# Hybrid attention and mLSTM layer: other steps for the side work of the attention loop, another order in the tail

## Chip, cores and metric

The kernel runs on the 8 cores of one Trainium2 chip. Each core computes one of the 8 samples, with no exchange between cores. The metric is the time on the device of the slowest core. Three runs of the kernel before took 657.91, 658.56 and 701.04 us, median 658.56.

## What is computed

One layer over 2048 latent tokens of width 1024, with 256 context tokens. A projection feeds two head groups, attention (8 heads) and an mLSTM, whose outputs are gated, joined and projected, and added to the scaled input before a LayerNorm. The parts that matter here:

```python
def one_block(args):                      # attention, latent queries, 2304 keys
    qn_i, qr_i = args
    s = jnp.einsum('bqhd,bkhd->bhqk', qn_i, kn) + jnp.einsum('bqhr,bkr->bhqk', qr_i, kr)
    p = jax.nn.softmax(s.astype(jnp.float32) * scale, axis=-1).astype(v.dtype)
    return jnp.einsum('bhqk,bkhd->bqhd', p, v)
...
hb = jax.nn.sigmoid(o_m) * h_cell.transpose(0, 2, 1, 3).reshape(b, t, W_B).astype(o_m.dtype)
hb = layer_norm(hb.reshape(b, t, H_B, DH_B)).reshape(b, t, W_B) * mh_g + skip * xc
y_a = att * jax.nn.silu(z_a)
y_b = hb * jax.nn.silu(z_m)
y = jnp.concatenate([y_a, y_b], axis=-1) @ w_out
...
h_new = layer_norm(ALPHA * h + gate * y) * ln_g + ln_b
```

Here `h` is the LayerNorm of the input `x`.

## The kernel before

The program first makes the projections and the mLSTM (0 to some 318 us of the profiled execution). The change touches only what follows: the attention stage and its tail.

**Pairs and steps.** The attention stage has 16 *pairs* P, one for each of four blocks of 512 queries and each of four pairs of heads. A pair has 18 *steps* r, nine for each of its two heads, and each step takes two tiles of 128 keys. Step g = 18 P + r consists of a score (two matmuls of 512 columns, L1554) into one of two PSUM pairs, an exponential of 128x1024 on ScalarE (L1625), and, two steps later on TensorE, the product of those probabilities with V (eight matmuls of 65 columns, L1572). The score of step g waits for the exponential of step g - 2. ScalarE does nothing but exponentials in the loop. After each nine steps VectorE normalises the sums and multiplies the gate in (`end`, L1705 and L1710).

**Side work.** All other work of the stage is put into the gaps by one list `steps`, written out by a loop over g. Every engine walks the same list in order and executes its own part of each entry, so the order within an engine is that of the list; semaphores join the engines. The entries are:

- `aux`: work of TensorE in a bank of its own that VectorE then empties. Kinds: `k` and `v`, projections of keys and values for the next pair of heads (pairs 0 to 2 only); `qn` and `qr`, the two parts of the next pair's queries; `y`, transposes of the pair's attention output; `mix`, transposes of a normalised mLSTM tile, which VectorE scales and adds (L1696) and GpSimd multiplies by a gate (L1435). Two banks alternate while P < 4, one is used after that. An `aux` matmul waits until the one before it in the same bank has been emptied.
- `mix1`, `mixs`, `mix3` on GpSimd and `mix2`, `mix4` on VectorE: the mLSTM tile of this pair. mix1 multiplies by the output gate (L1411, L1414), mix2 takes statistics (L1718, L1722), mix3 makes the reciprocal root (L1427, L1429), mix4 normalises into `xh` (four tensor_scalar of 128 columns, L1730), mixs makes the skip term (four operations, L1419).
- `scale` and `row` on GpSimd: `wout` times the gate (pairs 1 to 3), a bias row times a constant (pair 3).
- `res1` and `res2` on GpSimd, the residual of one tile of 128 tokens in two halves: two tensor_scalar (L1450) and two multiplies (L1454), then two adds (L1459). From pair 3 on for tiles 0 to 11; in pairs 8 to 15, at step 15, also one of the two parts for tiles 12 to 15.
- `op`: one output matmul of 512 columns (L1580) for a tile of 128 tokens; eight form one half of the tile's output in one PSUM bank, from pair 4 on. The first (k = 4) waits until VectorE has emptied the bank by `oadd` (L1747), which adds it to the residual.
- `ostat`, `odev`, `ofin` on VectorE and `ors` on GpSimd: LayerNorm of the finished tile, from pair 5 on. odev (L1758) and ofin (L1765) are two scalar_tensor_tensor each, with both tensor inputs in SBUF.

**Tail.** After the last step the tiles 12 to 15 get their output matmuls, VectorE adds and takes statistics, ScalarE scales, GpSimd multiplies and adds for tiles 11 to 14, and VectorE finishes tile 15. SyncE issues the loads of residual tiles and all stores, in one queue: a store waits for ofin, and the load of the tile three further waits for that store.

Of the kernel before, what the change touches and what calls it, by code (L numbers as in the profile page):

```python
# [9 lines left out]
ALU = mybir.AluOpType  # L10
# [41 lines left out]
def build_nc():  # L52
# [1183 lines left out]
    KV_AT = (1, 3, 5, 7, 8, 10, 11, 12, 15, 16)  # L1236
    SCALE_AT = {1: (5, 9, 13), 2: (5, 9, 13), 3: (4, 6)}
    OUT_AT = {0: (4,), 1: (5,), 2: (6,), 3: (7,), 4: (0,), 5: (1, 2), 6: (3,)}
    for g in range(18 * 16 + 2):
        P, r = g // 18, g % 18  # L1240
        for i in ((0, 1), (), (2, 3, 4))[g] if g < 3 else ():
            add("v", 0, i)
        if P < 16:
            steps.append(("score", g))
        if g >= 2:
            steps.append(("pv", g - 2))
            if (g - 2) % 9 == 8:
                steps.append(("end", (g - 2) // 9))
        if P == 16:
            continue  # L1250
        if r == 0:
            steps.append(("mix1", P))
        if r == 2 and P >= 1:
            add("mix", P - 1)
        if g == 286:
            add("mix", 15)
        if r == 3:
            steps.append(("mixs", P))
        if r == 4 and P >= 1:
            add("y", P - 1)  # L1260
        if r in (6, 13) and P < 15:
            add("qn" if r == 6 else "qr", P + 1)
        if P < 3 and r in KV_AT:
            i = KV_AT.index(r)
            add("k" if i < 5 else "v", P + 1, i % 5)
        if r == 9:
            steps.append(("mix2", P))
        if r == 11:
            steps.append(("mix3", P))
        if r == 14:  # L1270
            steps.append(("mix4", P))
        if r in SCALE_AT.get(P, ()):
            steps.append(("scale", 3 * (P - 1) + SCALE_AT[P].index(r)))
        if P == 3 and r == 8:
            steps.append(("row", 0))
        if 3 <= P < 15 and r in (7, 12):
            steps.append(("res1" if r == 7 else "res2", P - 3))
        if P >= 8 and r == 15:
            steps.append(("res1" if P % 2 == 0 else "res2", 12 + (P - 8) // 2))
        if P >= 4:  # L1280
            for hf in range(2):
                for k in OUT_AT.get(r - 9 * hf, ()):
                    steps.append(("op", (P - 4, hf, k)))
# [12 lines left out]
    for hf in range(2):  # L1296
        steps.append(("tail", (1, hf, (4, 5, 6, 7, 0, 1, 2))))
    for lt in range(2):
        for hf in range(2):
            steps.append(("tail", (lt, hf, (3,))))  # L1300
    for lt in (2, 3):
        for hf in range(2):
            steps.append(("tail", (lt, hf, (4, 5, 6, 7, 0, 1, 2, 3))))
    ano = {k: i for i, k in enumerate(aux)}
    last_b = max(i for i in range(len(aux)) if abank[i] == 1)
# [28 lines left out]
    xno = {j: 4 * i for i, j in enumerate(n for what, n in steps if what == "res1")}  # L1334

    with nc.Block() as block:
# [62 lines left out]
        def _(eng):  # L1399
# [44 lines left out]
            def residual(j, part):  # L1444
                if part == 1:
                    e.wait_ge(d_res[j], 32)
# [57 lines left out]
        def _(eng):  # L1504
            e = Eng(eng)

            def auxiliary(i):
# [23 lines left out]
                else:  # L1531
# [85 lines left out]
        def _(eng):  # L1617
# [231 lines left out]
```

## Time and profile before

| | |
|---|---|
| time, median of 3 runs | 658.56 us |
| profiled execution, its own time | 658.1 us |
| span of the slowest core (6) in it | 656.6 us |
| spans of the other cores | 653.2 to 655.5 us |
| attention loop, core 6, first to last exponential | 319.9 to 628.6 us |
| PE, DVE, ACT, POOL busy, share of the span | 82%, 70%, 68%, 52% |
| PE, DVE, ACT, POOL busy, 421.69 to 440.25 us (18.56 us, pair 5) | 17.52, 14.49, 17.54, 13.83 us |
| pair 1 on core 6: length, mean granted clock | 22.29 us, 0.92 |

PE is TensorE, DVE VectorE, ACT ScalarE, POOL GpSimd. Busy times are those of the engine's instructions; matmuls overlap, and their modelled ends make TensorE look fuller than it is. The span is that of one execution and leaves out what lies before the first and after the last instruction. The profile is of core 6 unless a core is named.

### The profile page before, as it was taken

The numbers are of one execution on the slowest core, as the hardware profiler recorded it, in microseconds if no ns is written. First come the engines' busy times: TensorE is split into PE (matmuls) and PEld (weight loads), VectorE is DVE, ScalarE is ACT, GpSimd is POOL, SyncE is SP. The second block draws the span as 40 slices with busy tenths as digits, with TensorE's granted clock in tenths as the row PEclk, the third lists the DMA queues.
The fourth block names the chain that finished last, engine by engine and source line by source line (L and its number), as shares of the span: only waits on it lengthen the run. The fifth ranks groups of instructions, "written<-read, shape, count | busy, mean of one in ns | idle before, by whom it ended". The sixth has DMA issues, their size and how long they took to land.

```text
span 656.6 us, 16404 instructions; the slowest of 8 cores (653.2 to 656.6 us)
## 1 busy us (share of the span) xinstructions
PE 538.5 (82%) x5433; PEld 328.0 (50%) x5527; DVE 460.1 (70%) x1261; ACT 447.7 (68%) x643; POOL 339.8 (52%) x414
## 2 busy tenths in 40 slices
PE   0337699868788999999778888999999999999991
PEld 0334445634344555555455555555555555555540
DVE  2746663427877647778788864777778878888767
ACT  1212464634656645666687989999999899998944
POOL 5000460043425531311316569678779898998847
PEclk9999699979989999999998999999999999999996
DMA  8996657094006950000570033022151122211014
GB/s 190 187 143 193 190 74 112 2 60 38 1 2 118 76 69 2 1 1 1 106 197 2 1 92 88 19 66 65 35 146 50 65 66 98 66 57 41 3 34 160
DMA packets 39282, 47.90 MB, mean 73 GB/s; under 512 B 9856, under 2 KB 31360, under 8 KB 39008
## 3 DMA queue, kind: packets, MB, share of 16 engines
q0 software_dynamic: 15872, 14.14, 18.0%
q1 hardware_dynamic: 23328, 32.71, 16.8%
q8 instruction: 47, 0.77, 0.5%
q14 instruction: 35, 0.29, 0.2%
HBM read 50.37 MB, written 8.39 MB: 90 GB/s over the span
## 4 chain that ended last, share of the span: by engine, by line
PE 26%; ACT 9%; DVE 8%; issue 6%; POOL 2%; DVEq 0%; ACTq 0%; POOLq 0%
PE pair L1554 12%; ACT PT L1625 9%; PE pair L1572 5%; PE pair L1580 5%; PE pair L1539 2%; DVE xh L1730 1%; DVE Kn L1669 1%; DVE Kn L1670 1%; PE pair L1519 1%; DVE Ot L1710 1%; DVE VA L1674 1%; POOL wout L1442 1%; DVE st6o L1776 1%; PE pair L1515 0%; PE pair L1568 0%
## 5 line engine op out<-in xcount | busy, mean ns | idle before, releaser
L1625 ACT ACTIVATE PT<-pair 128x1024 bf16<-128x1024 f32 x288 | 281.0, 1021 | 27.8 <-PE pair L1554 23.5
L1572 PEld LDWEIGHTS pair<-VA,PT 128*128 128x128 bf16 x2304 | 108.3, 97 | 65.8 <-issue 2.0
L1554 PE MATMUL pair<-Q,Kn 128*128 128x512 bf16 x414 | 125.2, 380 | 12.1 <-ACT PT L1625 9.5
L1572 PE MATMUL pair<-VA,PT 128*128 128x65 bf16 x2304 | 116.8, 193 | 1.3 <-ACT PT L1625 0.6
L782 POOL TENSOR_TENSOR Vw<-Vtm,wt 128x516 bf16<-128x516 bf16 x36 | 38.0, 1060 | 69.9 <-PE pair L933 65.7
L1580 PE MATMUL pair<-wout,ycatT 128*128 128x512 bf16 x217 | 70.6, 379 | 2.8 <-DVE uT L1747 0.7
L1554 PEld LDWEIGHTS pair<-Q,Kn 128*128 128x128 bf16 x432 | 34.4, 97 | 36.5 <-issue 18.3
L1011 ACT ACTIVATE Cs<-Cst,Et 128x129 bf16<-128x129 f32 x128 | 40.8, 394 | 10.9 <-DVE Cst L1121 10.9
L1554 PE MATMUL pair<-Q,Kh 128*128 128x512 bf16 x140 | 41.7, 378 | 4.3 <-ACT PT L1625 3.2
L311 PE MATMUL pair<-uT,rope 128*128 128x512 bf16 (+1 forms) x156 | 35.5, 392 | 11.8 <-DVE uT L520 11.3
L1121 DVE SCALAR_TENSOR_TENSOR Cst<-Cst,Et,pair 128x129 f32<-128x129 f32 x136 | 38.0, 342 | 7.2 <-PE pair L923 7.2
L898 PE MATMUL pair<-uT,WBa 128*128 128x512 bf16 (+1 forms) x139 | 36.0, 408 | 5.7 <-ACT rope L978 3.9
L257 POOL TENSOR_SCALAR stats<-stats 128x2 f32<-128x2 f32 x4 | 0.8, 189 | 65.0 <-DVE stats L505 64.8
L1435 POOL TENSOR_TENSOR ycatT<-uT 128x512 bf16<-128x512 f32 x16 | 18.5, 1156 | 29.2 <-DVE uT L1696 29.1
L795 POOL TENSOR_TENSOR wq<-rope 128x512 bf16<-128x512 f32 (+1 forms) x13 | 13.3, 1020 | 37.6 <-ACT rope L978 33.2
L1419 POOL TENSOR_SCALAR uT<-xcT,vecs_sb 128x128 f32<-128x128 bf16 x64 | 31.1, 500 | 1.2
L311 PEld LDWEIGHTS pair<-uT,rope 128*128 128x128 bf16 x160 | 17.0, 108 | 28.2 <-issue 14.2
L1687 DVE TENSOR_TENSOR Q<-pair,rope 64x512 bf16<-64x512 f32 x30 | 20.7, 690 | 14.8 <-PE pair L1539 14.5
L898 PE MATMUL pair<-uT,WBb 128*128 128x512 bf16 x122 | 29.1, 379 | 2.0 <-DVE Q L1083 0.9
L463 ACT ACTIVATE xmT<-pair 128x512 bf16<-128x512 f32 (+1 forms) x10 | 5.6, 557 | 36.8 <-PE pair L311 36.8
L884 PE MATMUL pair<-WBa,uT 128*128 128x512 bf16 x123 | 29.3, 379 | 0.9 <-ACT uT L990 0.7
L1112 DVE TENSOR_TENSOR S0m<-pair,tri_b 128x512 bf16<-128x512 f32 x32 | 22.0, 688 | 11.4 <-PE pair L917 11.1
(286 smaller groups left out, 1186.9 us busy)
## 6 DMA issues: line engine op xcount, KB each, us to landing
ycatT<-w_ada POOLq DMA_DIRECT2D x4, 1024.0 KB, 27.9
extra<-x SPq DMA_DIRECT2D x6, 512.0 KB, 8.0
Kh<-x SPq DMA_DIRECT2D x6, 512.0 KB, 10.3
uT<-x SPq DMA_DIRECT2D x12, 256.0 KB, 3.9
out<-uT SPq DMA_DIRECT2D x12, 256.0 KB, 2.5
xcT<-x SPq DMA_DIRECT2D x10, 256.0 KB, 3.4
out<-xcT SPq DMA_DIRECT2D x10, 256.0 KB, 2.4
qnT<-x SPq DMA_DIRECT2D x4, 512.0 KB, 4.0
```

The costliest lines, as they stand in the source:

```text
L311: m = eng.matmul(bk[:, 0:N], lhsT=wxm[:, k, f * 128:(f + 1) * 128], rhs=uT[:, k, t0:t0 + N], start=(k == 0), stop=(k == 7))
L782: eng.tensor_tensor(out=Vw[n % 2][:, :, 0:129], in0=Vtm[:, ti, :, 0:129], in1=wt[:, dd, ti, :].unsqueeze(2).to_broadcast([128, 4, 129]), o ...
L884: m = eng.matmul(bk[:], lhsT=uT[:, k, t0 + f * 128:t0 + f * 128 + 128], rhs=W[:, k, :], start=(k == 0), stop=(k == 7))
L898: m = eng.matmul(bk[:, 0:N], lhsT=W[:, k, :], rhs=uT[:, k, t0:t0 + N], start=(k == 0), stop=(k == 7))
L1011: m = eng.activation(out=Cs[(n + 1) % 2][:, h, 0:129], in_=Cst[:, h, 0:129], func=AF.Copy, scale=Et[:, dd, ti, h:h + 1])
L1112: eng.tensor_tensor(out=S0m[n % 2][:], in0=bX.rearrange("p (h t) -> p h t", t=128), in1=tri_b[:, dd, :].unsqueeze(1).to_broadcast([128, 4, ...
L1121: m = eng.scalar_tensor_tensor(out=Cst[:, h, 0:129], in0=Cst[:, h, 0:129], scalar=Et[:, dd, ti, h:h + 1], in1=pupd[:, h, 0:129], op0=ALU.m ...
L1419: m = eng.tensor_scalar(out=xs[:, h, :], in0=xcT[:, h, 256 + c * 128:384 + c * 128], scalar1=vecs[:, V_SKIP + h:V_SKIP + h + 1], scalar2=1 ...
L1554: m = eng.matmul(SC[g % 2][:, 512 * k:512 * k + 512], lhsT=KA[hp][a][:, kt * 128:kt * 128 + 128], rhs=Qp[P % 2][a][:], start=True, stop=True)
L1572: m = eng.matmul(ACC[a][:, t, 0:65], lhsT=PT[g % 3][:, k, 128 * t:128 * t + 128], rhs=VA[:, kt, 2 * hp + a, 0:65], start=False, stop=(kt = ...
L1580: m = eng.matmul(bk, lhsT=ycatT[:, k, j * 128:j * 128 + 128], rhs=wout[:, k, 512 * hf:512 * hf + 512], start=(k == 4), stop=(k == 3))
L1625: eng.activation(out=PT[n % 3][:].rearrange("p k t -> p (k t)"), in_=SC[n % 2][:], func=AF.Exp, scale=ATT_SCALE).then_inc(a_exp, 1)
```

## The change

The list `steps` gets other places. Output matmuls stand one in each of eight following steps (r = 0 to 7 for the first half, 9 to 16 for the second), where before two steps of each half had none or two. mix moves from step 2 to 3, mixs from 3 to 4, y from 4 to 5, qn from 6 to 8 and behind oadd. For P >= 3 the two matmuls of qr are split over steps 12 and 13. In pairs 0 to 2 the k projections stand at steps 0, 2, 4, 6, 7 and the v projections at 9, 10, 12, 14, 15; mix2, mix3, mix4 stand at 11, 13, 17 there and at 6, 7, 14 afterwards (before: 9, 11, 14 everywhere). res1 moves from 7 to 8, odev from 5 to 4. For tiles 12 to 15 one of the two multiplies of res1 goes to res2. In the tail, tile 12 is completed before tile 13 is begun, and VectorE does the last scaling of tile 15 with its last add in one operation that ScalarE did before.

```diff
-    KV_AT = (1, 3, 5, 7, 8, 10, 11, 12, 15, 16)
+    KV_AT = (0, 2, 4, 6, 7, 9, 10, 12, 14, 15)
     SCALE_AT = {1: (5, 9, 13), 2: (5, 9, 13), 3: (4, 6)}
-    OUT_AT = {0: (4,), 1: (5,), 2: (6,), 3: (7,), 4: (0,), 5: (1, 2), 6: (3,)}
+    OUT_K = (4, 5, 6, 7, 0, 1, 2, 3)
...
-        if r == 2 and P >= 1:
+        if r == 3 and P >= 1:
             add("mix", P - 1)
...
-        if r == 3:
+        if r == 4:
             steps.append(("mixs", P))
-        if r == 4 and P >= 1:
+        if r == 5 and P >= 1:
             add("y", P - 1)
-        if r in (6, 13) and P < 15:
-            add("qn" if r == 6 else "qr", P + 1)
+        if r == 12 and 3 <= P < 15:
+            steps.append(("qr0", len(aux)))
+        if r == 13 and P < 15:
+            add("qr", P + 1)
...
-        if r == 9:
-            steps.append(("mix2", P))
-        if r == 11:
-            steps.append(("mix3", P))
-        if r == 14:
-            steps.append(("mix4", P))
+        for at, early, what in ((6, 11, "mix2"), (7, 13, "mix3"), (14, 17, "mix4")):
+            if r == (early if P < 3 else at):
+                steps.append((what, P))
...
-        if 3 <= P < 15 and r in (7, 12):
-            steps.append(("res1" if r == 7 else "res2", P - 3))
+        if 3 <= P < 15 and r in (8, 12):
+            steps.append(("res1" if r == 8 else "res2", P - 3))
...
-                for k in OUT_AT.get(r - 9 * hf, ()):
-                    steps.append(("op", (P - 4, hf, k)))
+                if 0 <= r - 9 * hf < 8:
+                    steps.append(("op", (P - 4, hf, OUT_K[r - 9 * hf])))
...
+        if r == 8 and P < 15:
+            add("qn", P + 1)
         if P >= 5:
-            for at, what in ((0, "ostat"), (1, "ors"), (5, "odev"), (11, "ofin")):
+            for at, what in ((0, "ostat"), (1, "ors"), (4, "odev"), (11, "ofin")):
...
     for hf in range(2):
-        steps.append(("tail", (1, hf, (4, 5, 6, 7, 0, 1, 2))))
-    for lt in range(2):
-        for hf in range(2):
-            steps.append(("tail", (lt, hf, (3,))))
-    for lt in (2, 3):
+        steps.append(("tail", (0, hf, (3,))))
+    for lt in (1, 2, 3):
         for hf in range(2):
             steps.append(("tail", (lt, hf, (4, 5, 6, 7, 0, 1, 2, 3))))
...
                 if part == 1:
+                    first = 1 if j >= 12 else 2
...
-                    for hf in range(2):
+                    for hf in range(first):
                         e.wait_ge(p_x, xno[j] + 1 + hf)
                         eng.tensor_tensor(out=H[j][hf], in0=H[j][hf], in1=in_halves(gA)[hf], op=ALU.mult).then_inc(p_x, 1)
                 else:
+                    if j >= 12:
+                        e.wait_ge(p_x, xno[j] + 2)
+                        eng.tensor_tensor(out=H[j][1], in0=H[j][1], in1=in_halves(gA)[1], op=ALU.mult).then_inc(p_x, 1)
...
-            e.wait_ge(a_rso, 14)
-            for hf in range(2):
-                e.wait_ge(v_devt, 4 + hf)
-                eng.activation(out=H[15][hf], in_=H[15][hf], func=AF.Copy, scale=rs).then_inc(a_sc[hf], 1)
...
             for hf in range(2):
-                e.wait_ge(a_sc[hf], 4)
-                eng.tensor_tensor(out=quarters(H[15][hf]), in0=quarters(H[15][hf]), in1=lnb_half(hf), op=ALU.add).then_inc(v_xo, 1)
+                e.wait_ge(a_rso, 14)
+                e.wait_ge(v_devt, 4 + hf)
+                eng.scalar_tensor_tensor(out=quarters(H[15][hf]), in0=quarters(H[15][hf]), scalar=mvt[3][:, 1:2], in1=lnb_half(hf),
+                                         op0=ALU.mult, op1=ALU.add).then_inc(v_xo, 1)
```

## Rows read from the trace of the kernel before

**Rows 1.** Span and clock of core 7, of the list of cores.

```profile
core 7: 655.5 us, clock 0.960
```

**Rows 2.** Stretches, core 7: us, busy us (instructions) PE, PEld, DVE, ACT, POOL; clock.

```profile
320.56:383.59 63.03, 52.19 (x644) 33.04 (x643) 52.83 (x132) 52.96 (x56) 30.39 (x37) 1.00 0.37 87
401.38:420.87 19.49, 17.99 (x211) 10.77 (x208) 13.63 (x41) 17.55 (x19) 15.57 (x19) 1.00 0.10 28
420.87:476.54 55.67, 53.64 (x634) 32.42 (x630) 43.46 (x127) 52.60 (x55) 41.50 (x51) 1.00 0.17 56
476.54:627.41 150.87, 143.04 (x1681) 86.56 (x1677) 121.69 (x333) 140.53 (x145) 129.53 (x154) 1.00 0.21 66
```

**Rows 3.** Waits of TensorE, 320 to 384 us: total, times, longest us.

```profile
PE pair L1529 <- DVE VA L1674: 6.3, 5, 1.9
```

**Rows 4.** Timeline of TensorE in pair 5: start, us, what.

```profile
423.64 0.38 PE L1515 MATMUL pair<-ident_b,xh 128*128 128x128 bf16 x4
423.86 0.38 PE L1580 MATMUL pair<-wout,ycatT 128*128 128x512 bf16 x1
...
427.87 0.59 PE L1539 MATMUL pair<-qnT,wq 128*128 128x512 bf16 x2
428.30 0.38 PE L1580 MATMUL pair<-wout,ycatT 128*128 128x512 bf16 x1
428.51 0.59 PE L1554 MATMUL pair<-Q,Kn 128*128 128x512 bf16 x2
429.19 0.59 PE L1554 MATMUL pair<-Q,Kn 128*128 128x512 bf16 x2
```

**Rows 5.** Timeline of VectorE in pair 5.

```profile
424.27 1.13 DVE L1696 SCALAR_TENSOR_TENSOR uT<-pair,vecs_sb,uT 128x128 f32<-128x128 bf16 x4 [0.24 <-PE pair L1515]
...
426.14 0.42 DVE L1690 COPY ycatT<-pair 128x512 bf16<-128x512 bf16 x1 [0.75 <-PE pair L1519]
...
430.67 0.86 DVE L1718 BATCH_NORM_STATS2 stm<-xcT 128x6 f32<-128x128 f32 x4
431.63 0.38 DVE L1722 BATCH_NORM_AGGREGATE mvm<-stm 128x2 f32<-128x6 f32 x4
...
435.62 1.39 DVE L1687 TENSOR_TENSOR Q<-pair,rope 64x512 bf16<-64x512 f32 x2 [0.88 <-PE pair L1539]
437.05 1.11 DVE L1730 TENSOR_SCALAR xh<-xcT,mvm 128x128 bf16<-128x128 f32 x4
438.20 0.69 DVE L1747 TENSOR_TENSOR xcT<-pair,xcT 128x512 f32<-128x512 f32 x1
```

**Rows 6.** Timeline of GpSimd in pair 5.

```profile
425.54 1.16 POOL L1435 TENSOR_TENSOR ycatT<-uT 128x512 bf16<-128x512 f32 x1 [2.28 <-DVE uT L1696]
...
428.94 1.51 POOL L1450 TENSOR_SCALAR uT<-uT,rsa,nmr 128x512 f32<-128x512 f32 x2
430.42 2.50 POOL L1454 TENSOR_TENSOR uT<-uT 128x512 f32<-128x512 f32 x2
...
433.23 1.03 POOL L1429 TENSOR_TENSOR mvm<-mvm,half 128x4 f32<-128x4 f32 x1
```

**Rows 7.** Timeline, VectorE beside GpSimd, pairs 8 to 12.

```profile
493.00 1.73 DVE L1730 TENSOR_SCALAR xh<-xcT,mvm 128x128 bf16<-128x128 f32 x4
...
508.77 1.82 DVE L1765 SCALAR_TENSOR_TENSOR xcT<-xcT,mvo,uT 128x512 f32<-128x512 f32 x1
...
510.00 1.72 POOL L1459 TENSOR_TENSOR qnT<-qnT,kvnT 128x512 f32<-128x512 f32 x1
...
549.84 3.10 DVE L1730 TENSOR_SCALAR xh<-xcT,mvm 128x128 bf16<-128x128 f32 x4
...
553.81 0.38 PE L1580 MATMUL pair<-wout,ycatT 128*128 128x512 bf16 x1 [0.68 <-DVE xcT L1747]
```

**Rows 8.** One line of VectorE: ns least, median, most; first and last start.

```profile
L1765 DVE SCALAR_TENSOR_TENSOR xcT<-xcT,mvo,uT x8: 740/744/1817, 452.0 to 622.6; 128x512 f32<-128x512 f32 x8
```

**Rows 9.** Timeline of the end, SyncE.

```profile
652.82 0.98 SPq L1393 DMA_DIRECT2D out<-uT  x2
```

More of the change, by code:

```diff
@@ L1304, in build_nc @@
     ano = {k: i for i, k in enumerate(aux)}
+    gno3, xno, nx = {}, {}, 0
+    for what, n in steps:
+        if what == "res1":
+            xno[n] = nx
+            for hf in range(1 if n >= 12 else 2):
+                gno3[n, hf] = nx + 3 + hf
+            nx += 3 if n >= 12 else 4
+        elif what == "res2" and n >= 12:
+            nx += 1
+            gno3[n, 1] = nx
     last_b = max(i for i in range(len(aux)) if abank[i] == 1)
@@ L1333, in build_nc @@
     rno = {j: i for i, j in enumerate(n for what, n in steps if what == "res2")}
-    xno = {j: 4 * i for i, j in enumerate(n for what, n in steps if what == "res1")}
     with nc.Block() as block:
@@ L1455, in residual @@
                 else:
+                    if j >= 12:
+                        e.wait_ge(p_x, xno[j] + 2)
+                        eng.tensor_tensor(out=H[j][1], in0=H[j][1], in1=in_halves(gA)[1], op=ALU.mult).then_inc(p_x, 1)
                     e.wait_ge(p_row, 1)
                     for hf in range(2):
-                        e.wait_ge(p_x, xno[j] + 3 + hf)
+                        e.wait_ge(p_x, gno3[j, hf])
                         eng.tensor_tensor(out=H[j][hf], in0=H[j][hf], in1=in_halves(brow)[hf], op=ALU.add).then_inc(p_res, 1)
@@ L1505, in _, with auxiliary @@
             e = Eng(eng)
-            def auxiliary(i):
+            def auxiliary(i, part=None):
                 kind = aux[i][0]
@@ L1537, in auxiliary @@
                     e.wait_ge(p_wq, 8)
-                    for c in range(2):
+                    for c in (0, 1) if part is None else (part,):
                         m = eng.matmul(bk, lhsT=wq[:, c, hp, lo:lo + 128], rhs=qnT[:, c, qs], start=(c == 0), stop=(c == 1))
+                    if part == 0:
+                        return
                 m.then_inc(t_aux, 1)
@@ L1584, in _ @@
             for what, n in steps:
-                if what == "aux":
-                    auxiliary(n)
+                if what == "qr0":
+                    auxiliary(n, 0)
+                elif what == "aux":
+                    auxiliary(n, 1 if aux[n][0] == "qr" and aux[n][1] >= 4 else None)
                 elif what == "score":
```

## Prediction

> **What bounds the kernel now.** I read the list of cores first: core 7 ran at full clock through the whole attention stage and took 655.5 us [rows 1]; it is the core I reckon with, because core 6, the slowest, also had a dip of its clock in pair 1. Next come the stretches of busy time, one for each part of the attention stage [rows 2]. The reader is to see that ScalarE is busy 52.60 of 55.67 us in pairs 5 to 7. One pair is 18 steps of one exponential, so 17.5 us is what a pair must take and 18.56 us what it takes. Pairs 8 to 15 take 18.86 us each, pair 4 takes 19.49, and pairs 0 to 2 take 21.0 each, where VectorE is busy 52.83 of 63.03 us, as much as ScalarE. So ScalarE is the bound, and the gain to be had is its idle time: 1.0 us a pair late, 3.5 us a pair early. The waits of TensorE say what makes the early idle time: a V projection that waits for VectorE to empty its bank [rows 3].
>
> For the late idle time I read TensorE's timeline [rows 4]. From one score to the next a step without extra work takes 429.19 - 428.51 = 0.68 us; a q projection adds 428.30 - 427.87 = 0.43, one output matmul 0.21, four transposes 0.22. ScalarE's step is 0.975 us, so a step has room for 0.30 us of extra work. What lies above that is idle time of ScalarE, since only two score banks exist.
>
> **The change, part by part.**
> *Output matmuls one per step.* Before, a pair has steps with 0.54 (transposes, output matmul and, by its 264 columns, 0.11 for the zeroing), 0.44, 0.43, 0.64, 0.64 and 0.43 us of extras. Above 0.30 that is 0.24 + 0.14 + 0.13 + 0.34 + 0.34 + 0.13 = 1.3 us. After it, mix and y transposes with one output matmul (0.43 each), qn alone, and the two halves of qr with one output matmul each (0.43 each): five times 0.13, 0.65 us. An exponential after a gap is followed sooner, which returns some 0.05 us per stall, before and after. Pair: 18.56 - 0.5 = about 18.0 us.
>
> *Keys early, V late (pairs 0 to 2).* No work leaves VectorE: 52.83 / 3 = 17.6 us a pair stays and is the floor. Followed bank by bank, the 1.9 us stall at the third V projection goes, as mix2 (0.86 + 0.38) no longer stands just ahead of the V copies. In its place come waits of 0.1 to 0.4 us wherever a key matmul finds its bank not yet copied (each key copy is two casts, 1.4 us, against a step of 0.975). I get 19.5 to 19.6 us a pair, so 58.7 for 63.03: **-4.3 us**, bounds -9 (the floor) and 0.
>
> *Pair 3 and 4.* mix3 now runs on GpSimd ahead of the row scaling and the residual, so xh is ready in time for pair 4's transposes; no odev and ofin exist yet. 19.49 becomes 18.0: **-1.5 us** (bounds -1.9, 0).
>
> *Where steps went: GpSimd and VectorE in pairs 5 to 15.* This is the part I distrust. mix moves from step 2 to 3, and its GpSimd multiply with it; odev moves to 4, ahead of y; mix2 from 9 to 6; mix3 on GpSimd from 11 to 7, now ahead of the residual's six big operations, where it used to stand between the fourth and the fifth. Before, ofin (VectorE, step 11) fell on mix3's 1.03 us power of four columns [rows 6], and xh (step 14) started in the instant when the residual's last operation ended: 1.11 us for four [rows 5]. What happens when they meet instead stands in [rows 7]. One ofin, 0.74 us in the median [rows 8], took 1.82 when it met a residual add, and that queue's next add took 1.72 for 1.27. The four xh took 1.73 us beside GpSimd's tensor_scalar and 3.10 beside its tensor_tensor, where each waits for one whole operation. They take turns. After the 3.10 us, TensorE's first output matmul stood 0.68 us for the late oadd.
>
> Now the order after, in us from the start of step 3's score. Mix on VectorE 1.3 to 2.4 (0.63 after its transposes, as 423.64 to 424.27). First odev to 3.0; GpSimd's multiply (1.16) has queued behind it and gets the next turn, to 4.1; second odev to 4.7, y (0.42) to 5.1, mix2 to 6.3, oadd (0.69) to 7.0. Step 9's output matmul is ready at 6.9 and starts at 7.15: stall 0.25. qn to 8.35, normalisation of the pair's first half to 9.4. GpSimd: mix3 waits for mix2 and ends at 7.8, the two tensor_scalar of the residual (1.51) at 9.3, then its two multiplies (2.50) and two adds. ofin, ready at 9.4, meets the multiplies: the two end at 11.1 and 12.75 in place of 10.8. qr (1.39) ends at 14.1. xh meets the second add, which runs to 15.1: first xh ends at 15.2. What follows on GpSimd decides the rest, and the oadd behind it has to be ready at 16.1.
> - Pairs 5 to 7: nothing follows; xh done 15.95, oadd 16.6, stall 0.65.
> - Even pairs from 8: two tensor_scalar follow; as the 1.73 us case, xh done 16.55, stall 1.25.
> - Odd pairs from 9: the multiply moved out of `res1` and two adds follow, three turns: xh done 18.9, oadd 19.6, stall 3.6.
> A stall falls in the pair after. Pair 5 takes 18.25, pairs 6 to 8 take 18.9 each, 9, 11 and 13 take 19.5, pairs 10, 12 and 14 take 21.85, pair 15 (no q work) 19.15. Pairs 5 to 7: 56.05 for 55.67, **+0.4**. Pairs 8 to 15: 18.9 + 3 x 19.5 + 3 x 21.85 + 19.15 = 162.1 for 150.87, **+11.2**. Without any meeting it would be 18.0 each: -1.7 and -7.0. These are the two ends; I take the upper one because the residual's operations follow each other without a gap, so a late xh can't slip past them.
>
> By the rule of the Trainium skill (SBUF — State Buffer, "Who interferes with whom") a VectorE instruction with two SBUF inputs contends with a GpSimd instruction that reads SBUF, and whoever issues first holds the shared ports. The rule speaks against this change: by it the sum is 664 us, while by the median 0.74 us of ofin it would be 643. The 1.82 and 1.72 us rows agree with the rule.
>
> *DMA.* No transfer changes. Loads of the next tile wait for ofin's store, which gets up to 2 us later; residual work asks for them most of a pair later, so they stay hidden. If not, GpSimd waits, with the next pair's mix1 queued behind.
>
> *Tail.* Tile 12 is complete 12 matmuls (2.6 us) earlier, and the last tile loses a pass over ScalarE. But GpSimd has three tiles of three multiplies and adds behind tile 11's, starts them when it did before, and the last transfers, issued from 652.82 on [rows 9], stood close behind its last one. VectorE's two last operations now meet this queue and take two turns from it, and tile 15's transfers stand behind tile 14's on SyncE. **+0.7 us**, bounds -1.5 and +1.5.
>
> **Sum.** Core 7: 655.5 - 4.3 - 1.5 + 0.4 + 11.2 + 0.7 = 662.0. The profiled execution took 658.1 for a slowest span of 656.6, 1.5 more; it lies 0.45 under the median of 658.56. So 662.0 + 1.5 + 0.45 = **664 us**.
>
> **Rivals.**
> 1. *They hardly meet.* A start a few tenths different lets both engines pass. Then pairs 5 to 15 take 18.0: 655.5 - 4.3 - 1.5 - 1.7 - 7.0 = 641.0, with 2.0 that is **643 us**. For it: the median of ofin is 0.74 [rows 8]. Against it: that is so because nothing big ran beside it.
> 2. *They meet, but slack pays part.* Pairs 5 to 8 have no stall, the odd ones lose one turn instead of three: pairs at 18.1, 18.4 and 19.6, 6 us below the time before all told: **650 us**.
> 3. *Slower by over 2%: the long stalls stop being confined to three pairs.* GpSimd is busy 129.5 of 150.9 us in pairs 8 to 15 [rows 2]; each turn it gives VectorE costs it 0.45 us. If it carries work over into the next pair, mix1, mix2 and with them oadd come late in each of the seven, and 9, 11, 13 and 15 take 21.85 too: + 2.4 x 4, **673 us**. A stall of 3.6 us that brings TensorE to half clock, as core 6 showed in pair 1, adds to it. It decides from 2 us of backlog at the pair's start on.
> 4. *The change does nothing*, since stalls only move: **658.5**.
>
> **Numbers.** Forecast 0.45 (own range 656 to 670), rival 1 0.13, rival 2 0.26, rival 3 0.13, rival 4 0.03. 2% is 13 us, about what a measurement tells from no change: under 645.4 lies rival 1 and little else, 0.14; over 671.7 rival 3 and a tail of the forecast, 0.14; between them 0.72. The range takes rival 1's centre and reaches to rival 3: 643 to 672.
>
> **What would show it.** Right: pairs 10, 12 and 14 near 22 us with TensorE waiting for oadd at their first step; xh at 5 us in odd pairs, ofin near 3.3 for two; pairs 0 to 2 near 19.6. Wrong: xh at 1.1 to 1.7 throughout and pairs at 18.0; or pairs 0 to 2 still at 21, with a key matmul waiting where the V one did.

## The result, and the profile after

The changed kernel takes **674.18 us** (median of 4 runs, 671.66 to 676.50), the kernel before, run beside it, 659.13. The ratio is 1.0214, with a 95% interval from 1.0184 to 1.0244: slower by 2.1%, and whether by more than 2% the interval leaves open. The kernel before had one execution of 701.04 us in a slower state of the chip, which the ratio leaves out. The forecast was 664, the range 643 to 672.

The list of cores comes first again (span, mean granted clock of TensorE). The profiled execution took 675.33 us.

```profile
core 1: 673.8 us, clock 0.949
...
core 7: 667.7 us, clock 0.963
```

Core 7, which stands for the others, went from 655.5 [rows 1] to 667.7, and core 1 took 6.1 us more. Here are core 7's stretches in the order of [rows 2] (pairs 0 to 2, pair 4, pairs 5 to 7, pairs 8 to 15), and a short one at the start of pair 10. The columns are us, busy us of PE, PEld, DVE, ACT and POOL, granted clock, DMA share and GB/s.

```profile
318.54:378.50 59.96, 52.50 (x645) 33.14 (x645) 53.27 (x132) 52.97 (x55) 29.22 (x36) 1.00 0.42 91
396.09:414.09 18.00, 17.69 (x211) 10.88 (x210) 10.75 (x36) 17.59 (x19) 16.42 (x20) 1.00 0.15 30
414.09:470.03 55.94, 53.71 (x633) 32.97 (x629) 51.40 (x124) 52.87 (x55) 41.32 (x50) 1.00 0.15 49
470.03:638.56 168.53, 149.55 (x1682) 90.57 (x1678) 148.89 (x338) 141.24 (x145) 134.01 (x155) 0.95 0.20 61
...
511.90:515.30 3.40, 3.20 (x16) 1.56 (x17) 2.77 (x11) 1.02 (x1) 2.02 (x4) 0.50 0.03 8
```

Against [rows 2]: -3.1 us in pairs 0 to 2, -1.5 in pair 4, +0.3 in pairs 5 to 7, and **+17.7 in pairs 8 to 15**. With -0.2 in pair 3, -2.0 ahead of the attention stage (320.56 to 318.54) and +1.0 in the tail (what is left of the span behind the last exponential: 29.1 for 28.1) that is the +12.2 of core 7. The engines do the same work in pairs 8 to 15: ScalarE is busy 141.24 us for 140.53. VectorE's busy time grew from 121.69 to 148.89 for 338 instructions in place of 333, which is no work but waiting inside instructions, and the mean granted clock fell from 1.00 to 0.95. By length (from an exponential to the one 18 later) pairs 8 to 15 take 19.33, 18.89, **23.38**, 19.28, **24.46**, 18.98, **24.62** and 19.60 us.

TensorE's waits in the whole attention stage (total, times, longest, us) are headed by one place. It has three lines, as the accumulator has three names:

```profile
PE pair L1593 <- DVE xcT L1758: 6.6, 4, 3.7
PE pair L1593 <- DVE uT L1758: 6.1, 4, 3.8
PE pair L1593 <- DVE qnT L1758: 5.8, 3, 3.8
```

L1593 is the output matmul, L1758 oadd: 18.5 us in 11 waits, where before there were 2.0 us in 3. The timeline says how oadd comes so late. Here is VectorE at the end of pair 9 (start, us, what; pair 10 begins at 508.25):

```profile
501.81 3.32 DVE L1776 SCALAR_TENSOR_TENSOR xcT<-xcT,mvo,uT 128x512 f32<-128x512 f32 x2
505.16 1.39 DVE L1698 TENSOR_TENSOR Q<-pair,rope 64x512 bf16<-64x512 f32 x2
506.58 4.65 DVE L1741 TENSOR_SCALAR xh<-xcT,mvm 128x128 bf16<-128x128 f32 x4
511.26 0.69 DVE L1758 TENSOR_TENSOR uT<-pair,uT 128x512 f32<-128x512 f32 x1
```

and GpSimd beside it: the regular residual's multiplies (L1462) and adds (L1470), then the three operations of the extra tile (L1466, L1470).

```profile
502.86 1.72 POOL L1462 TENSOR_TENSOR qnT<-qnT,uT 128x512 f32<-128x512 f32 x1
504.54 1.72 POOL L1470 TENSOR_TENSOR rope<-rope,kvnT 128x512 f32<-128x512 f32 x1
506.22 1.26 POOL L1470 TENSOR_TENSOR qnT<-qnT,kvnT 128x512 f32<-128x512 f32 x1
507.45 1.26 POOL L1466 TENSOR_TENSOR extra<-extra,uT 128x512 f32<-128x512 f32 x1
508.68 2.47 POOL L1470 TENSOR_TENSOR extra<-extra,kvnT 128x512 f32<-128x512 f32 x2
```

Two ofin take 3.32 us and two GpSimd operations beside them 1.72 in place of 1.26. Four xh take 4.65 us: they end at 507.57, 508.79, 510.01 and 511.23, each 0.1 us behind one of the last four GpSimd operations. oadd stands behind them, and TensorE behind oadd:

```profile
512.10 0.58 PE L1593 MATMUL pair<-wout,ycatT 128*128 128x512 bf16 x1 [3.77 <-DVE uT L1758]
512.48 1.06 PE L1567 MATMUL pair<-Q,Kn 128*128 128x512 bf16 x2
```

Two scores took 0.59 us in [rows 4] and take 1.06 here: in the wait TensorE's clock has gone from 2.4 to 1.2 GHz, as the short stretch above shows (0.50). So the exponential of this step comes not 3.77 but 4.47 us late. From here on, a **wait** is TensorE's idle time for oadd, as in these rows, and a **stall** the lateness of the exponential; at full clock the stall is 0.1 us longer than the wait, at half clock 0.7.

Before, the same four xh met the same queue. That was not in the rows the prediction rested on; this is pair 9 of before, whose next pair begins at 513.67:

```profile
507.62 0.75 DVE L1765 SCALAR_TENSOR_TENSOR xcT<-xcT,mvo,uT 128x512 f32<-128x512 f32 x1
...
510.46 3.05 DVE L1730 TENSOR_SCALAR xh<-xcT,mvm 128x128 bf16<-128x128 f32 x4
513.54 0.69 DVE L1747 TENSOR_TENSOR uT<-pair,uT 128x512 f32<-128x512 f32 x1
```

xh began 3.21 us ahead of the next pair there and 1.67 after the change (+1.54), and took 3.05 and 4.65 us (+1.60). So oadd ends 3.1 us later in the pair: 0.56 us into it before, 3.70 after.

### The profile page after: what moved, and what is told of

Its sections match the earlier page's. It is cut to its first block, busy times and chain, and to the rows that moved or that the text cites. A ratio compares the mean times of both kernels' runs of the same rounds, so it can differ in the third digit from the quotient of the medians.

```text
span 673.8 us, 16494 instructions; the slowest of 8 cores (667.0 to 673.8 us)
## 1 busy us (share of the span) xinstructions
PE 551.4 (82%) x5527; PEld 330.9 (49%) x5527; DVE 495.5 (74%) x1261; ACT 447.5 (66%) x641; POOL 344.9 (51%) x414
## 4 chain that ended last, share of the span: by engine, by line
PE 17%; DVE 17%; issue 9%; ACT 6%; POOL 1%; POOLq 0%; DVEq 0%; ACTq 0%
PE pair L1567 8%; ACT PT L1640 6%; PE pair L1585 4%; PE pair L1593 3%; DVE xh L1741 3%; DVE Q L1698 2%; DVE Ot L1721 1%; DVE Q L1690 1%; DVE rope L1776 1%; DVE Q L1691 1%; DVE uT L1776 1%; DVE xcT L1776 1%; DVE VA L1685 1%; DVE Kn L1680 1%; PE pair L1550 1%
## 5 line engine op out<-in xcount | busy, mean ns | idle before, releaser
L1567 PE MATMUL pair<-Q,Kn 128*128 128x512 bf16 x432 | 130.4, 383 | 4.7 <-ACT PT L1640 4.2
L1593 PE MATMUL pair<-wout,ycatT 128*128 128x512 bf16 x256 | 88.6, 386 | 19.0 <-DVE xcT L1758 6.6
L1567 PE MATMUL pair<-Q,Kh 128*128 128x512 bf16 x144 | 44.1, 388 | 0.9 <-ACT PT L1640 0.5
L1442 POOL TENSOR_TENSOR ycatT<-uT 128x512 bf16<-128x512 f32 x16 | 22.6, 1413 | 38.5 <-DVE uT L1707 38.5
L1593 PEld LDWEIGHTS pair<-wout,ycatT 128*128 128x128 bf16 x256 | 25.0, 98 | 27.9 <-issue 20.2
L1741 DVE TENSOR_SCALAR xh<-xcT,mvm 128x128 bf16<-128x128 f32 x64 | 36.0, 622 | 0.5
L884 PE MATMUL pair<-WBb,uT 128*128 128x512 bf16 x128 | 31.5, 391 | 0.0
L1707 DVE SCALAR_TENSOR_TENSOR uT<-pair,vecs_sb,uT 128x128 f32<-128x128 bf16 x64 | 18.0, 345 | 17.0 <-PE pair L1526 17.0
```

The costliest lines, as they stand in the source:

```text
L884: m = eng.matmul(bk[:], lhsT=uT[:, k, t0 + f * 128:t0 + f * 128 + 128], rhs=W[:, k, :], start=(k == 0), stop=(k == 7))
L1442: eng.tensor_tensor(out=ycatT[:, 4:8, c * 128:c * 128 + 128], in0=y1, in1=zm_at(b, cc), op=ALU.mult).then_inc(p_y, 1)
L1567: m = eng.matmul(SC[g % 2][:, 512 * k:512 * k + 512], lhsT=KA[hp][a][:, kt * 128:kt * 128 + 128], rhs=Qp[P % 2][a][:], start=True, stop=True)
L1593: m = eng.matmul(bk, lhsT=ycatT[:, k, j * 128:j * 128 + 128], rhs=wout[:, k, 512 * hf:512 * hf + 512], start=(k == 4), stop=(k == 3))
L1741: m = eng.tensor_scalar(out=xh[:, h, :], in0=xw[:, h, :], scalar1=mv[:, h, 0:1], scalar2=mv[:, h, 1:2], op0=ALU.subtract, op1=ALU.mult)
```

## The experiments

All run beside the kernel before, whose median in their groups lay between 656.95 and 660.39 us, so two experiments are compared by their ratios. Waits, stalls and pair lengths are core 7's where no core is named.

**Is it the extra residual operations at the odd pairs' step 15?** The first edit puts them elsewhere:

```
-        if P >= 8 and r == 15:
-            steps.append(("res1" if P % 2 == 0 else "res2", 12 + (P - 8) // 2))
+        if P >= 8 and P % 2 == 0 and r == 15:
+            steps.append(("res1", 12 + (P - 8) // 2))
+        if (P in (10, 12, 14) and r == 1) or (P == 15 and r == 8):
+            steps.append(("res2", 12 + (P - 10) // 2 if P < 15 else 15))
```

> The changed kernel, with GpSimd's residual operations of tiles 12 to 15 in other places: res1 stays at step 15 of pairs 8, 10, 12, 14, res2 goes from step 15 of the odd pairs to step 1 of pairs 10, 12, 14 and step 8 of pair 15. Theory (xh waits for each GpSimd operation that follows the residual): in pairs 9, 11 and 13 nothing follows, so xh takes some 2 us in place of 4.65, pairs 10, 12 and 14 take 19.0 to 19.6 us in place of 23.4 to 24.6, TensorE keeps its full clock, and the time is some 14 us under the changed kernel's. Rival (VectorE is late because mix2 and odev stand ahead of oadd, whatever GpSimd does): the pairs stay over 23 us, no gain.

Measured: 656.53 us, ratio 0.9965 (0.9946 to 0.9985). Pairs 10, 12 and 14 take 18.91, 18.88 and 18.91 us, TensorE waits 0.8 to 1.2 us at the first step of each pair from 6 on, and the granted clock stays full. The same four xh in pair 9:

```profile
506.82 1.75 DVE L1743 TENSOR_SCALAR xh<-xcT,mvm 128x128 bf16<-128x128 f32 x4
```

The second leaves them where they are and takes away their length only, so that instructions, order and waits are the same. It computes the residual of tiles 12 to 15 on 4 of 512 columns:

```
+            def cut(t, j):
+                return t[:, :, 0:2] if j >= 12 else t
-                        eng.tensor_tensor(out=H[j][1], in0=H[j][1], in1=in_halves(gA)[1], op=ALU.mult).then_inc(p_x, 1)
+                        eng.tensor_tensor(out=cut(H[j][1], j), in0=cut(H[j][1], j), in1=cut(in_halves(gA)[1], j), op=ALU.mult).then_inc(p_x, 1)
...
```

> The changed kernel with the residual operations of tiles 12 to 15 on 4 of 512 columns each; their output is therefore left unscaled by the residual in the other columns. Same instructions, order and waits, only their time is gone. Theory (each xh waits for one whole GpSimd operation): xh under 2 us in every pair, pairs 9 to 15 at 18.95 us, TensorE at full clock after pair 4, time near 656. Rival (order and waits delay oadd, not the operations' length): pairs 10, 12, 14 stay over 23 us, time near 674.

Measured: 654.08 us, 0.9959 (0.9945 to 0.9974), pairs 9 to 15 between 18.6 and 19.3. ofin still takes 3.3 us against the regular residual, but xh is free as soon as the long operations end:

```profile
503.19 3.34 DVE L1779 SCALAR_TENSOR_TENSOR xcT<-xcT,mvo,uT 128x512 f32<-128x512 f32 x2
...
507.99 1.75 DVE L1744 TENSOR_SCALAR xh<-xcT,mvm 128x128 bf16<-128x128 f32 x4
...
508.85 0.20 POOL L1469 TENSOR_TENSOR extra<-extra,uT 128x4 f32<-128x4 f32 x1
509.00 0.54 POOL L1473 TENSOR_TENSOR extra<-extra,kvnT 128x4 f32<-128x4 f32 x2
```

By the ratios, 2.5% or 16 us of the changed kernel hang on the duration of these few operations at this place.

**How much does one turn cost?** The change had also moved one multiply of each extra tile from the even pairs to the odd ones. Put back:

```
-            for hf in range(1 if n >= 12 else 2):
+            for hf in range(2):
-            nx += 3 if n >= 12 else 4
+            nx += 4
...
-                    if j >= 12:
-                        e.wait_ge(p_x, xno[j] + 2)
-                        eng.tensor_tensor(out=H[j][1], in0=H[j][1], in1=in_halves(gA)[1], op=ALU.mult).then_inc(p_x, 1)
```

> The changed kernel with the second multiply of tiles 12 to 15 back in the first part of their residual (step 15 of pairs 8, 10, 12 and 14), as before the change; the odd pairs' step 15 keeps two adds. Theory (the four normalising operations of VectorE wait for one whole GpSimd operation each): in pairs 9, 11 and 13 one turn fewer, the four take 3.4 to 3.6 us in place of 4.65 and the stall at the next pair's first step 3.2 to 3.4 us in place of 4.45; in the even pairs they meet one multiply more, and the stall behind them grows from 1.2 to 1.7 to 2.4 us. Sum of the two about nothing; 669 us if the half clock stays away at a stall of 3.3 us, 674 if it comes. Rival: the order of arrival decides it, not the number of operations in the queue: the four stay at 4.6 us in the odd pairs, the even ones get longer too, 677 us or more.

Measured: 669.85 us, 1.0161 (1.0132 to 1.0190), 0.5% or 3.5 us under the changed kernel. xh takes 3.67 us in pair 9, one turn less: 0.98 us, where a whole GpSimd operation takes 1.26. The even pairs' xh is done before the multiply's turn comes, so the stall behind them stays at 1.23; there the expectation was wrong. TensorE waits 2.79, 2.77 and 2.80 us behind the odd pairs, in place of 3.77, 3.73 and 3.76; the stalls are 2.86, 3.47 and 3.03, as the clock is full, half and changing in them. The clock shows both of its sides after the same wait. Pair 10 on core 7, then on core 2:

```profile
510.85:531.73 20.88, 17.92 (x214) 11.03 (x210) 19.51 (x44) 17.64 (x19) 16.76 (x20) 1.00 0.19 52
```

```profile
511.97:534.48 22.51, 19.55 (x213) 11.77 (x210) 19.51 (x44) 17.78 (x20) 16.76 (x20) 0.92 0.14 48
```

TensorE had waited 2.79 us on either. Core 7 kept 2.4 GHz, core 2 fell to 1.2 and lost 1.6 us more. Cores 5 and 7 kept their clock here, six did not.

**Is spreading the output matmuls a gain?** On the kernel before, with no other move than that of the q projections:

```
-    OUT_AT = {0: (4,), 1: (5,), 2: (6,), 3: (7,), 4: (0,), 5: (1, 2), 6: (3,)}
+    OUT_K = (4, 5, 6, 7, 0, 1, 2, 3)
-                for k in OUT_AT.get(r - 9 * hf, ()):
-                    steps.append(("op", (P - 4, hf, k)))
+                if 0 <= r - 9 * hf < 8:
+                    steps.append(("op", (P - 4, hf, OUT_K[r - 9 * hf])))
...
```

with the q steps of pairs from 3 on as in the change. That is a second move, and one of VectorE's work too: the two casts of qn stand behind oadd, at step 8, and no longer ahead of it, at step 6.

> The kernel before, with only TensorE's work spread: one output matmul per step, and for pairs from 3 on qn at step 8 behind oadd and qr halved over steps 12 and 13. All work of GpSimd and VectorE but qn keeps its step. Theory (spreading gains, the loss is in the other moves): pairs 5 to 9 at 18.05 to 18.2 us in place of 18.56, pairs 10, 12, 14 at 19.0 with the old stall of 0.7, the time 5 to 6 us under before. Rival (spreading makes oadd the wait, as TensorE's next matmul comes right behind): pairs at 18.9, the time no lower or up to 4 us above before.

Measured: **668.21 us** beside 658.95, 1.0142 (1.0114 to 1.0170). The theory fell, and the side it had priced as the rival came true, larger. Pairs 6 to 8 do get shorter (18.39, 18.34, 18.45 for 18.56), but in pairs 9 to 13 a stall of 1.6 to 2.0 us stands at the first step, in pairs 14 and 15 of 2.4 and 2.8, where before every second pair had 0.7 and the others none. Pair 9's end on VectorE, with pair 10 beginning at 512.94:

```profile
507.53 2.42 DVE L1773 SCALAR_TENSOR_TENSOR xcT<-xcT,mvo,uT 128x512 f32<-128x512 f32 x2
509.98 1.39 DVE L1695 TENSOR_TENSOR Q<-pair,rope 64x512 bf16<-64x512 f32 x2
511.40 2.72 DVE L1738 TENSOR_SCALAR xh<-xcT,mvm 128x128 bf16<-128x128 f32 x4
514.16 0.69 DVE L1755 TENSOR_TENSOR uT<-pair,uT 128x512 f32<-128x512 f32 x1
```

xh starts 1.54 us ahead of the next pair and not 3.21. Where those 1.7 us went shows in pair 8, ahead of which neither kernel has a long stall. Before, with pair 8 beginning at 476.54 (CAST is qn, BATCH_NORM_STATS2 the start of mix2):

```profile
483.49 0.68 DVE L1679 CAST Q<-pair 64x512 bf16<-64x512 f32 x1 [0.62 <-PE pair L1539]
...
485.52 0.86 DVE L1718 BATCH_NORM_STATS2 stm<-xcT 128x6 f32<-128x128 f32 x4
...
488.86 0.74 DVE L1765 SCALAR_TENSOR_TENSOR qnT<-qnT,mvo,uT 128x512 f32<-128x512 f32 x1
...
491.90 1.74 DVE L1730 TENSOR_SCALAR xh<-xcT,mvm 128x128 bf16<-128x128 f32 x4
```

and with the spread, where it begins at 474.75:

```profile
483.76 0.68 DVE L1687 CAST Q<-pair 64x512 bf16<-64x512 f32 x1 [0.51 <-PE pair L1543]
...
485.07 0.86 DVE L1726 BATCH_NORM_STATS2 stm<-xcT 128x6 f32<-128x128 f32 x4
...
488.17 1.76 DVE L1773 SCALAR_TENSOR_TENSOR qnT<-qnT,mvo,uT 128x512 f32<-128x512 f32 x1
...
491.38 2.55 DVE L1738 TENSOR_SCALAR xh<-xcT,mvm 128x128 bf16<-128x128 f32 x4
```

qn's casts begin 9.01 us into the pair and not 6.95, and mix2 queues behind them: it begins at 10.32 and not 8.98. ofin then comes late enough to meet the residual's adds (1.76 us for 0.74), and xh begins at 16.63 and not 15.36. So the trace puts the lost slack down to qn's place in VectorE's order. No run moves the output matmuls without qn, so how much of the 9 us is theirs stays open.

The other way round, the changed kernel with the uneven pattern:

```
-    OUT_K = (4, 5, 6, 7, 0, 1, 2, 3)
+    OUT_AT = {0: (4,), 1: (5,), 2: (6,), 3: (7,), 4: (0,), 6: (1, 2), 7: (3,)}
-        if r == 12 and 3 <= P < 15:
+        if r == 12 and P == 3:
...
```

> The changed kernel with its output matmuls back in the uneven pattern of before (one at steps 0 to 4, two at step 6, one at step 7 of each half pair, since the last needs the y copy of step 5) and the q projection of each pair in one piece; all else as changed. Theory: the long stalls come from the three residual operations that stand at the odd pairs' step 15, and spreading only shifts time between steps. Undone, a pair without a stall is 0.4 us longer and the stall behind it 0.4 us shorter: 672 to 676 us, pairs 10, 12 and 14 again 23.5 to 24.6 with stretches at half clock. Rival, after the run in which the spread alone cost 9 us: the shortened pairs are what takes the normalisation's slack away, so giving 0.4 us a pair back saves more than it costs: stalls after the even pairs under 0.5 us, after the odd ones near 3.5, 663 to 668 us.

Measured: 674.44 us, 1.0217 (1.0182 to 1.0251), the same as the changed kernel; pairs 10, 12 and 14 take 23.5, 24.8 and 23.2 us, pairs 5 to 9 the same lengths within 0.04. So the even pattern of output matmuls and the halved qr neither give nor cost anything in the changed kernel. qn stays behind oadd at step 8 in this run too; in the changed kernel mix2 stands at step 6, ahead of it.

**Keys early, V late, alone** on the kernel before (the steps of pairs 0 to 2 only):

```
-    KV_AT = (1, 3, 5, 7, 8, 10, 11, 12, 15, 16)
+    KV_AT = (0, 2, 4, 6, 7, 9, 10, 12, 14, 15)
...
+        for at, early, what in ((9, 11, "mix2"), (11, 13, "mix3"), (14, 17, "mix4")):
+            if r == (early if P < 3 else at):
+                steps.append((what, P))
```

> The kernel before, with only the order of pairs 0 to 2 changed as the change does (keys early, V late, mix, y, qn, mix2 to mix4 later). Theory: 20.57, 19.70 and 19.70 us for pairs 0 to 2, as in the changed kernel, in place of 21.38, 20.83, 20.83, so 3 us under before. Rival (part of that gain comes from the moves in later pairs): under 2 us.

Measured: 655.97 us, 0.9966 (0.9949 to 0.9984). Pairs 0 to 2 take 20.57, 19.70 and 19.70 us, 3.1 less than before; nothing follows it later.

**The old steps of mix, y, odev, mix2, mix3 and the residual** in the changed kernel from pair 5 on:

```
-        if r == 3 and P >= 1:
+        if r == (3 if P < 5 else 2) and P >= 1:
             add("mix", P - 1)
...
         for at, early, what in ((6, 11, "mix2"), (7, 13, "mix3"), (14, 17, "mix4")):
+            if P >= 5:
+                at = {"mix2": 9, "mix3": 11, "mix4": 14}[what]
...
-            for at, what in ((0, "ostat"), (1, "ors"), (4, "odev"), (11, "ofin")):
+            for at, what in ((0, "ostat"), (1, "ors"), (5, "odev"), (11, "ofin")):
```

> The changed kernel, with mix, mixs, y, odev, mix2, mix3 and res1 back at their old steps from pair 5 on; the output matmuls, q, pairs 0 to 4, the split of the last residuals and the tail stay changed. Theory (ofin meets the residual's multiplies only in the new places): ofin 1.4 us for two in place of 3.3, pairs 6 to 9 at 18.1 in place of 18.95; in odd pairs from 9 on three GpSimd operations still follow the residual when xh comes, so xh takes 3 to 4 us and pairs 10, 12, 14 some 19.5 to 20.5; no half clock; some 17 to 19 us under the changed kernel, 3 to 5 under before. Rival (the spread matmuls are what stalls): pairs stay at 18.9 or more.

Measured: 667.52 us, 1.0138 (1.0103 to 1.0172), 11 us over what was expected. This kernel has mix2 at step 9 behind qn at step 8, as the one with the spread, and still has the multiply in the odd pairs: waits of 0.2 us behind pairs 5 to 7, 1.6 to 1.7 behind the even ones, 2.9 to 3.1 behind the odd ones. The old places take 0.8 us off the long wait, and no more. ofin is still caught, once in place of twice, and xh takes three long turns:

```profile
503.20 2.42 DVE L1778 SCALAR_TENSOR_TENSOR xcT<-xcT,mvo,uT 128x512 f32<-128x512 f32 x2
...
507.08 3.68 DVE L1743 TENSOR_SCALAR xh<-xcT,mvm 128x128 bf16<-128x128 f32 x4
```

**Does oadd need to stand behind xh?** xh is wanted only at the next pair's step 3, oadd's bank at its step 0. So mix4 goes behind oadd, to step 17 (for pairs 4 to 14):

```
         for at, early, what in ((6, 11, "mix2"), (7, 13, "mix3"), (14, 17, "mix4")):
-            if r == (early if P < 3 else at):
+            if r == (early if P < 3 else at) and (P < 3 or what != "mix4"):
                 steps.append((what, P))
...
+        if P >= 3 and r == (14 if P in (3, 15) else 17):
+            steps.append(("mix4", P))
```

> The changed kernel with mix4 (the four xh) behind the second oadd on VectorE, at step 17, for pairs 4 to 14; nothing else moved. Theory (xh hurts because oadd is queued behind it): TensorE waits at most 0.2 us at step 0, the xh still take up to 4.6 us in odd pairs, but now the statistics of the finished tile, the normalisation and mix are behind them, so 1 to 3 us of the loss come back at steps 3 to 9 of pairs 10, 12, 14; other pairs at 18.0 to 18.2 in place of 18.95 and 19.3; 648 to 655 us. Rival (the loss is VectorE's total load, wherever it stands): at least 667.

Measured: 654.96 us, 0.9972 (0.9959 to 0.9984), 2.4% or 16 us under the changed kernel. The stall at the first step is gone. xh is as slow as ever, and now the transposes wait for it, 0.39 us:

```profile
503.02 0.69 DVE L1760 TENSOR_TENSOR uT<-pair,uT 128x512 f32<-128x512 f32 x1 [0.20 <-PE pair L1595]
503.63 4.15 DVE L1743 TENSOR_SCALAR xh<-xcT,mvm 128x128 bf16<-128x128 f32 x4
```

```profile
507.93 0.38 PE L1528 MATMUL pair<-ident_b,xh 128*128 128x128 bf16 x4 [0.39 <-DVE xh L1743]
```

A part of the gain is given back: pairs 10, 12 and 14 lose 0.7 us at step 3 and 1.9 at step 5 (20.4 to 20.7 us each), pairs 9 and 13 lose 1.2 at step 5. There y's transposes wait for the mix, which has queued behind xh too. The longest wait is 1.7 us, and the clock stays full.

**Both**, the extra operations moved and oadd first (the first edit and the one just shown, together):

> Both moves: the residual operations of tiles 12 to 15 as in e1_extra_moved, and mix4 behind oadd as in e8_oadd_before_xh. Theory: the stall of 0.94 us at step 0 of every pair from 6 on goes, pairs at 18.0 to 18.1, even ones up to 0.3 more; 9 us under e1_extra_moved, near 647 us, 1.8% under the kernel before. Rival (the stall moves to mix or to step 9): 654 or more.

Measured: **649.38 us**, 0.9891 (0.9875 to 0.9907). By the ratios that is 5 us under the first edit alone, where 9 were expected: the wait at the first step is gone, but 0.7 to 1.2 us at step 5 of the odd pairs came in its place. The same kernel with the last tiles finished as before the change:

```
+    steps.append(("tail", (1, hf, (4, 5, 6, 7, 0, 1, 2))))
...
-                eng.scalar_tensor_tensor(out=quarters(H[15][hf]), in0=quarters(H[15][hf]), scalar=mvt[3][:, 1:2], in1=lnb_half(hf),
-                                         op0=ALU.mult, op1=ALU.add).then_inc(v_xo, 1)
+                e.wait_ge(a_sc[hf], 4)
+                eng.tensor_tensor(out=quarters(H[15][hf]), in0=quarters(H[15][hf]), in1=lnb_half(hf), op=ALU.add).then_inc(v_xo, 1)
```

> As e7_extra_moved_oadd_first, with the tail of the kernel before (order of the output matmuls and the last scaling on ScalarE). Theory (VectorE's last two operations take turns from GpSimd's queue, and the last transfers leave later): 0.5 to 1.0 us under e7. Rival (the earlier start of tile 12 pays): 0.5 to 2.5 us over e7.

Measured: 649.07 us, 0.9882 (0.9866 to 0.9898). By the cores' spans behind the last exponential the tail takes 27.9 to 28.3 us in place of 28.0 to 29.5; in the medians the two kernels can't be told apart. Last, every extra operation at step 1 of pairs 9 to 15 but tile 15's second part, which stays at step 8 of pair 15 (the edit is against the version just shown):

```
-        if P >= 8 and P % 2 == 0 and r == 15:
-            steps.append(("res1", 12 + (P - 8) // 2))
-        if (P in (10, 12, 14) and r == 1) or (P == 15 and r == 8):
-            steps.append(("res2", 12 + (P - 10) // 2 if P < 15 else 15))
+        if P >= 9 and r == 1:
+            steps.append(("res1" if P % 2 else "res2", 12 + (P - 9) // 2))
+        if P == 15 and r == 8:
+            steps.append(("res2", 15))
```

> As e9_same_old_tail, with res1 of tiles 12 to 15 moved too, from step 15 of the even pairs to step 1 of pairs 9, 11, 13, 15, so that no residual operation follows the regular one in any pair. Theory: in pairs 8, 10, 12, 14 xh meets at most the last add of the regular residual, so the 0.7 to 1.2 us at step 5 of pairs 9, 11, 13, 15 go; the regular residual starts 0.5 to 1.8 us later in pairs with one at step 1, which costs xh one turn, 1.3 us, behind oadd where it is covered; pairs 9 to 15 at 18.1 to 18.4, 2 to 4 us under e9, 645 to 647 us, 1.5 to 1.8% under before. Rival (the later residual makes ofin and xh meet more of it): no faster than 649.

Measured: 653.25 us beside 660.39, 0.9894 (0.9852 to 0.9936), no gain over the version before it. Stalls of up to 1.2 us stand at steps 5 to 9. odev, at step 4, now meets the moved operations in every pair from 9 on; in pair 10 it takes 3.14 us for two, where the version before it had 2.46 and the kernel before the change 1.54:

```profile
514.94 3.14 DVE L1780 SCALAR_TENSOR_TENSOR uT<-uT,mvo,extra 128x512 f32<-128x512 f32 x2
```

The two versions at 649.38 and 649.07 us, 1.1 and 1.2% under the kernel before, are the fastest found.

## Why the prediction was wrong, step by step

The mechanism is the one forecast: ofin and xh take turns with GpSimd, oadd comes late behind xh, TensorE waits at the next pair's first step, and pairs 10, 12 and 14 suffer most. The experiments with moved and with shortened extra operations bear it out. The pattern of pairs on the page is as forecast. The time was not: it is off by 5.7 us on core 7 (667.7 for 662.0) and by 4.5 us between core 7 and the median.

- **The long wait: 3.6 us predicted, 3.77, 3.73 and 3.76 measured.** The working holds too: four xh took 4.65 us where it had 18.9 - 14.1 = 4.8, two ofin 3.32 for 3.35.
- **What follows the wait is the step that failed.** The sum took a stall for as long as the wait. But in the wait TensorE goes to half clock, so each stall is 4.45 us, 0.64 more than at full clock (1.9 in all), and the two or three steps behind it are late again: steps 1 and 2 by 0.74 and up to 0.96 us, step 3 of pair 14 by 0.4 more, some 4.7 us over the three pairs. These 6.6 us account for the 6.4 by which pairs 8 to 15 exceed the 162.1 of the sum; the rest cancels. Half clock stood only in the slower rival, as something that "adds to it", for a wait of 3.6 us "as core 6 showed". What core 6 showed was more: it went to half clock and lost 1.5 us in pair 1 behind a wait of 1.91 us. With half clock priced, core 7 comes to 668.6, and the forecast to 670.6.
- **Stall behind even pairs: 1.25 predicted, 1.23 measured** (in pairs 11 and 15; 0.97 in 13, 0.87 in 9). Pairs 9, 11 and 13 took 57.2 us for 58.5.
- **Behind pairs 5 to 7: 0.65 predicted, 0.94 measured; step 9: 0.25 predicted, 0.07 measured.** Two ofin take 3.54 us there and not 3.35. By luck the two misses cancel: 55.94 us for 56.05. Pair 4 took 18.00, as predicted.
- **Pairs 0 to 2: 58.7 predicted, 59.96 measured**, so 3.1 us and not 4.3. The V copies no longer stop TensorE, but pair 0 takes 20.56 us: ScalarE stands 1.06 us ahead of its third exponential there, before as after. The change alone gave the same 3.1.
- **Tail: +0.7 predicted, +1.0 measured** in this execution.
- **From core 7 to the median: 1.95 us predicted, 6.5 measured.** Core 1 was 6.1 us over core 7. It lost that before the attention stage, which it reached at 325.0 us and core 7 at 318.5, in lines that the change doesn't touch. The two cores from 130 to 165 us differ in granted clock and work done:

```profile
130.00:165.00 35.00, 24.71 (x178) 13.95 (x175) 13.47 (x36) 13.54 (x32) 11.57 (x12) 0.80 0.68 46
```

```profile
130.00:165.00 35.00, 26.36 (x171) 15.11 (x171) 18.84 (x48) 15.51 (x38) 12.80 (x13) 0.86 0.88 46
```

The first row is core 1, the second core 7. Why core 1 lags there stays open. In the four executions of the changed kernel the slowest core lay 5.9, 2.7, 6.4 and 1.6 us over the median of the eight, and it was core 1, 6, 5 and 1. The 1.1 us between cores 7 and 6 that the forecast took over from one execution were too few.

The rivals: the long stalls of 3.6 us were not in each of the seven pairs, so the slower rival's own mechanism, 21.85 us in pairs 9, 11, 13 and 15 too, did not happen; its figure of 673 was near the result because of the clock. That they hardly meet (643) and that slack pays part (650) are refuted by xh's 4.65 us. Two of their sums are off as well: 6 us below 658.5 is 652.5 and not 650, and the 641.0 leaves out the tail's 0.7.

One step looked right and had been credited wrongly. The prediction gave the even output matmuls and the halved qr 0.5 us a pair, 5 us in all. The 0.5 us came (pair 5 takes 18.03 us for 18.56), but with the uneven pattern put back it still takes 18.07, so other moves of the change gave it; which ones, no run separates. And the same spread on the kernel before, with qn behind oadd, cost 9 us, as xh began later there, while xh already took 3.05 us in odd pairs. [Rows 7] had shown this as a wait of 0.68 us at 553.81: a row that says that no slack is left for whoever comes later.

The rule of the Trainium skill that the prediction weighed (SBUF — State Buffer, "Who interferes with whom") is about VectorE instructions with two SBUF inputs, and ofin, which is one, agrees: 3.32 us for two in place of 1.41 (2 x 0.74, overlapping). xh has one SBUF tensor as its input. For such a `tensor_scalar` the same section says that it can contend when it runs in a mode that uses two ports, and of that mode: "Whoever issues first gets the shared pair for the whole instruction". Which mode xh ran in the trace doesn't say; its four operations of 0.25 us (1.11 for four in [rows 5]) took 4.65 beside GpSimd operations of 1.26, each ending just behind one of these.

## What to carry to other kernels

Before moving a short operation of VectorE, list the long GpSimd operations that will be running when it is ready. Short ones beside a busy GpSimd queue can each wait for a whole long one, so four of 0.25 us cost 4.65, and whatever stands behind them in order gets the sum. Look at the order within VectorE as well when only TensorE's work seems to move: the casts of qn went with it, and mix2 behind them began 1.3 us later. Let the operation that frees TensorE's bank go ahead of those that have slack: that one move took 16 us off the changed kernel. And a forecast that has TensorE wait for several us must price what follows at half clock as well, here 1.5 to 2.7 us for each wait of 3.75.

## What the runs showed of the hardware

- The granted clock does not follow from a wait's length alone. In the kernel before, TensorE waits 1.91 us for a V bank in each of pairs 0 to 2 on every core; one of these 24 waits, core 6's in pair 1, was followed by half clock. The same 2.79 us left core 7 at 2.4 GHz and brought core 2 to 1.2. With the old places, pair 10's wait of 2.95 us left core 7 at full clock (21.19 us) and brought core 2 to half (23.80). With the spread on the kernel before even a wait of 2.12 us brought core 7 to half clock in pair 14, while one of 2.76 in pair 15 did not. The changed kernel's waits of 3.73 to 3.77 us did it all three times.
- A GpSimd operation of 1.26 us takes 1.72 when an ofin runs beside it, but keeps its 1.26 beside the xh that each wait for it: the short operations lose the time, the long ones nothing.
